# Loading an input already turned, and running a wide projection ahead of the gates

### What is the reference?

```python
xn = rms_norm(x, norm1_g[l])
h = xn @ w_in[l]
qa, ka, va, gdf, gdb, ra, qd, kd, vd = jnp.split(h, split_points, axis=-1)
oa = gla_mixer(qa, ka, va, gdf, gdb, ra, gla_up_f[l], ...)      # 4 heads, gated linear attention
od = dilated_mixer(qd, kd, vd, q_norm_g[l], k_norm_g[l], positions)
mixed = jnp.concatenate([oa, od], axis=-1).astype(x.dtype)
x = x + mixed @ w_out[l]
x = x + peer_ffn(rms_norm(x, norm2_g[l]), ...)
```

### Which lines change?

The host hands in `x` a second time, with the model dimension along partitions (`x_t`). The kernel loads that in four parts and splits it from SBUF; TensorE no longer turns it. The rows of `x` are still loaded, in one transfer, for the norm's squares, into a part of `h` that is free then. Two chunks of the first wide projection now come ahead of the gates, and the steps of the linear attention up to the decays move by half a tick. A copy on ScalarE at the start loads its table.

```diff
 def norm1_beside(...)
+    x_t = shaped(k.x[:, :], KC, T)
+    rows_at = mem.h3[:, :, H_VD - D:H_VD]
-    TICKS = (-AHEAD, -AHEAD, -AHEAD + 0.5, -AHEAD + 0.5)
-    SQUARES = [-AHEAD + 1.5 + 0.5 * b for b in range(4)]
+    TICKS = [-AHEAD + (b + 1) / PER_TICK for b in range(4)]
+    part = lambda b: slice(4 * b, 4 * b + 4)
     def load(sp):
         yield -AHEAD
...
-        for b in range(4):
-            if b == 2:
-                yield TICKS[b]
-            sp.dma_start(k.x3[:, :, cols(b)], x_rows[:, :, cols(b)]).then_inc(x_in[b], 16)
+        for b, tick in enumerate(TICKS):
+            yield tick
+            sp.dma_start(x_t[:, part(b), :], ins["x_t"][:, part(b), :]).then_inc(x_in[b], 16)
+        yield 0.5
+        sp.dma_start(rows_at, ins["x"].rearrange("(t p) d -> p t d", p=P)).then_inc(rows_in, 16)
         yield -AHEAD + 4
         sp.dma_start(k.const[:, FIRST_CONSTS:], ins["consts"][:, FIRST_CONSTS:]).then_inc(const_in, 16)
-    def tensor(pe):
-        yield 0
-        pe.wait_ge(ident_in, 16)
-        for b in range(4):
-            pe.wait_ge(x_in[b], 16)
...
-                    m = pe.transpose(turn_at(kc)[:, t * P:(t + 1) * P], k.x3[:, t, kc * P:(kc + 1) * P], k.c("ident"))
...
+    def pool(gp):
+        yield -AHEAD
+        gp.memset(k.sums[:, 0:1], 0.0).then_inc(table_ready, 1)
     def scalar(act):
+        yield -AHEAD
+        act.wait_ge(table_ready, 1)
+        act.activation(k.sums[:, 1:2], k.sums[:, 0:1], ACT.Copy)
...
-                act.activation(x_hi[:, kc, :], turn_at(kc), ACT.Copy, scale=gain[:, kc:kc + 1]).then_inc(x_high, 1)
-        for b, tick in enumerate(SQUARES):
...
-        yield 0.5
+                act.activation(x_hi[:, kc, :], x_t[:, kc, :], ACT.Copy, scale=gain[:, kc:kc + 1]).then_inc(x_high, 1)
+        yield 1.5
+        act.wait_ge(rows_in, 16)
+        act.activation(rows_at[:, 0, :], rows_at[:, 0, :], ACT.Square, accum_out=mem.ss1[:, 0:1]).then_inc(squared_act, 1)
         act.wait_ge(meaned, 1)
         act.activation(mem.sd1, mem.ms1, ACT.Sqrt).then_inc(rooted, 1)
...
     def vector(dve):
...
-                dve.scalar_tensor_tensor(x_lo[:, kc, :], turn_at(kc), gain[:, kc:kc + 1], x_hi[:, kc, :].bitcast(F32),
+                dve.scalar_tensor_tensor(x_lo[:, kc, :], x_t[:, kc, :], gain[:, kc:kc + 1], x_hi[:, kc, :].bitcast(F32),
                                          ALU.mult, ALU.subtract).then_inc(x_low, 1)
...
+        yield 1.5
+        dve.wait_ge(rows_in, 16)
+        x = rows_at[:, 1, :]
+        dve.tensor_tensor_reduce(x, x, x, 1.0, 0.0, ALU.mult, ALU.add, mem.ss1[:, 1:2]).then_inc(squared_dve, 1)
...
-    for n in range(2):
-        stream.chunks[n].needs = [(x_low, KC // 2 * (n + 1))]
+    for p, parts_in in need_at:
+        stream.chunks[p].needs = [(x_low, parts_in)]
 def gla_beside(...), in its programs of TensorE, ScalarE and VectorE
-        yield 2
+        yield 2.5
...
-        yield 4
+        yield 4.5
 def first_block(...)
-    order = [c for job in (gates, gla, dil) for c in job.in_order()] + out1.in_pairs()
+    order = gla.in_order()
+    order[2:2] = gates.in_order()
+    order += dil.in_order() + out1.in_pairs()
...
-    const_in = norm1_beside(k, mem, beside, stream)
+    const_in = norm1_beside(k, mem, beside, stream, ((0, 2), (1, 4), (2, KC // 2), (3, KC)))
 def lay_out(i)
+    a["x_t"] = np.ascontiguousarray(i["x"][0].T.reshape(KC, P, T).transpose(1, 0, 2))
```

More of the change, by code:

```diff
@@ L636, in __init__ @@
         self.top, self.den = area.take(DIL_H, NT), area.take(2, DIL_H, NT)
-        self.ms1, self.sd1, self.rstd1 = (area.take(NT) for _ in range(3))
+        self.ss1, self.ms1, self.sd1, self.rstd1 = (area.take(NT) for _ in range(4))
         area = Area(x[:, :])
@@ L663, in out_lo, with norm1_beside @@
         return self.act_r[:, at, :]
-def norm1_beside(k, mem, beside, stream, name="norm1"):
-    B, gain, ins = k.banks, k.c("norm1_g"), k.ins
+def norm1_beside(k, mem, beside, stream, need_at, name="norm1"):
+    gain, ins = k.c("norm1_g"), k.ins
     x_hi, x_lo = shaped(k.mix_r[:, :], KC, T), shaped(k.act_r[:, :], KC, T)
[L675 to L678, removed]
-    x_in = [k.sem(f"{name}_x_in{b}") for b in range(4)]
-    cols = lambda b: slice(b * 512, (b + 1) * 512)
-    turn_at = lambda kc: B[(4, 5, 6, 7, 2, 3, 4, 5)[kc // 2]][:, kc % 2 * T:(kc % 2 + 1) * T]
-    TICKS = (-AHEAD, -AHEAD, -AHEAD + 0.5, -AHEAD + 0.5)
-    SQUARES = [-AHEAD + 1.5 + 0.5 * b for b in range(4)]
-    x_rows = ins["x"].rearrange("(t p) d -> p t d", p=P)
+    x_t = shaped(k.x[:, :], KC, T)
+    rows_at = mem.h3[:, :, H_VD - D:H_VD]
+    gain_in, const_in, rows_in, x_high, x_low, squared_act, squared_dve, meaned, rooted, inverted = (
+        k.sem(f"{name}_{n}") for n in ("gain_in", "const_in", "rows_in", "x_high", "x_low", "squared_act", "squared_dve",
+                                       "meaned", "rooted", "inverted"))
+    x_in = [k.sem(f"{name}_x_in{b}") for b in range(4)]
+    table_ready = k.sem(f"{name}_table_ready")
+    TICKS = [-AHEAD + (b + 1) / PER_TICK for b in range(4)]
+    part = lambda b: slice(4 * b, 4 * b + 4)
@@ L686, in load @@
     def load(sp):
         yield -AHEAD
-        sp.dma_start(k.const[:, 0:FIRST_CONSTS], ins["consts"][:, 0:FIRST_CONSTS]).then_inc(ident_in, 16)
-        for b in range(4):
-            if b == 2:
-                yield TICKS[b]
-            sp.dma_start(k.x3[:, :, cols(b)], x_rows[:, :, cols(b)]).then_inc(x_in[b], 16)
+        sp.dma_start(k.const[:, 0:FIRST_CONSTS], ins["consts"][:, 0:FIRST_CONSTS]).then_inc(gain_in, 16)
+        for b, tick in enumerate(TICKS):
+            yield tick
+            sp.dma_start(x_t[:, part(b), :], ins["x_t"][:, part(b), :]).then_inc(x_in[b], 16)
@@ L693, in load @@
+        yield 0.5
+        sp.dma_start(rows_at, ins["x"].rearrange("(t p) d -> p t d", p=P)).then_inc(rows_in, 16)
         yield -AHEAD + 4
         sp.dma_start(k.const[:, FIRST_CONSTS:], ins["consts"][:, FIRST_CONSTS:]).then_inc(const_in, 16)
-    def tensor(pe):
-        yield 0
-        pe.wait_ge(ident_in, 16)
-        for b in range(4):
-            pe.wait_ge(x_in[b], 16)
[L701 to L704, removed]
-                    m = pe.transpose(turn_at(kc)[:, t * P:(t + 1) * P], k.x3[:, t, kc * P:(kc + 1) * P], k.c("ident"))
-                if kc % 2:
-                    m.then_inc(x_turned, 1)
+    def pool(gp):
+        yield -AHEAD
+        gp.memset(k.sums[:, 0:1], 0.0).then_inc(table_ready, 1)
@@ L712, in scalar @@
             if b == 0:
-                act.wait_ge(ident_in, 16)
+                act.wait_ge(gain_in, 16)
+            act.wait_ge(x_in[b], 16)
             for kc in range(4 * b, 4 * b + 4):
-                act.wait_ge(x_turned, kc // 2 + 1)
-                act.activation(x_hi[:, kc, :], turn_at(kc), ACT.Copy, scale=gain[:, kc:kc + 1]).then_inc(x_high, 1)
-        for b, tick in enumerate(SQUARES):
-            yield tick
-            act.wait_ge(x_in[b], 16)
-            act.activation(junk[:, 0, b, :], k.x3[:, 0, cols(b)], ACT.Square, accum_out=k.sums3[:, 0, b:b + 1]).then_inc(squared_act, 1)
-        yield 0.5
+                act.activation(x_hi[:, kc, :], x_t[:, kc, :], ACT.Copy, scale=gain[:, kc:kc + 1]).then_inc(x_high, 1)
+        yield 1.5
+        act.wait_ge(rows_in, 16)
+        act.activation(rows_at[:, 0, :], rows_at[:, 0, :], ACT.Square, accum_out=mem.ss1[:, 0:1]).then_inc(squared_act, 1)
         act.wait_ge(meaned, 1)
@@ L729, in vector @@
             yield tick
+            if b == 0:
+                dve.wait_ge(gain_in, 16)
             for kc in range(4 * b, 4 * b + 4):
                 dve.wait_ge(x_high, kc // 2 * 2 + 2)
-                dve.scalar_tensor_tensor(x_lo[:, kc, :], turn_at(kc), gain[:, kc:kc + 1], x_hi[:, kc, :].bitcast(F32),
+                dve.scalar_tensor_tensor(x_lo[:, kc, :], x_t[:, kc, :], gain[:, kc:kc + 1], x_hi[:, kc, :].bitcast(F32),
                                          ALU.mult, ALU.subtract).then_inc(x_low, 1)
[L734 to L745, removed]
+        yield 1.5
+        dve.wait_ge(rows_in, 16)
+        x = rows_at[:, 1, :]
+        dve.tensor_tensor_reduce(x, x, x, 1.0, 0.0, ALU.mult, ALU.add, mem.ss1[:, 1:2]).then_inc(squared_dve, 1)
+        dve.wait_ge(squared_act, 1)
+        dve.wait_ge(squared_dve, 1)
+        dve.tensor_scalar(mem.ms1, mem.ss1, 1.0 / D, EPS, ALU.mult, ALU.add).then_inc(meaned, 1)
+        yield 2
         dve.wait_ge(rooted, 1)
@@ L750, in norm1_beside @@
     beside.load.append(load)
-    beside.tensor.append(tensor)
+    beside.pool.append(pool)
     beside.scalar.append(scalar)
     beside.vector.append(vector)
-    for n in range(2):
-        stream.chunks[n].needs = [(x_low, KC // 2 * (n + 1))]
+    for p, parts_in in need_at:
+        stream.chunks[p].needs = [(x_low, parts_in)]
     return const_in
```

### Where does the old version spend its time?

One profiled execution on the slowest core, in us unless ns is written; L12 is line 12 of the kernel. 1 busy time (PEld: TensorE's weight loads), 2 busy tenths in 40 slices (PEclk: granted clock), 3 DMA queues, 4 the chain that ended last, 5 costly groups with the idle time before them and its releaser, 6 DMA issues. The chain is left out here.

```text
span 2287.4 us, 21862 instructions
## 1 busy us (share of the span) xinstructions
PE 2055.9 (90%) x8173; PEld 1334.5 (58%) x8173; DVE 1292.9 (57%) x2030; ACT 813.3 (36%) x1767; POOL 267.9 (12%) x267
## 2 busy tenths in 40 slices
PE   8999999989988989877778898899878899999997
PEld 6888888844444444422223344444323898999886
DVE  6555565455555456545556555555645756575555
ACT  6455565222221221212222222122132555355553
POOL 0000000011121121112121112211211000000000
PEclk9999999999999999989999999999999999999999
DMA  7555556499999999999999999999999655466662
GB/s 244 155 167 165 166 196 246 152 417 427 428 427 427 428 427 425 426 427 415 423 412 429 427 428 427 428 422 429 412 429 400 210 157 174 129 204 198 185 198 77
DMA packets 90201, 729.90 MB, mean 319 GB/s; under 512 B 10448, under 2 KB 10704, under 8 KB 53104
## 3 DMA queue, kind: packets, MB, share of 16 engines
q0 software_dynamic: 36864, 536.89, 55.3%
q1 hardware_dynamic: 53232, 191.63, 25.8%
HBM read 724.28 MB, written 4.19 MB: 318 GB/s over the span
## 5 line engine op out<-in xcount | busy, mean ns | idle before, releaser
L1519 PE MATMUL bank<-ring,work 128*128 128x512 f32 x2048 | 965.9, 615 | 193.9 <-ACT work L1600 190.0
L1778 DVE CUSTOM_DVE_ANT_0 ring<-ring,mix_t 128x2048 f32<-128x2048 f32 x256 | 586.9, 2292 | 552.9 <-DMA ring<-in_peer_rows_dram,work 551.1
L1519 PEld LDWEIGHTS bank<-ring,work 128*128 128x128 f32 x2048 | 376.1, 193 | 705.9 <-issue 381.6
L490 DVE TENSOR_TENSOR ring_r<-ring,ring_r 128x1024 fp32r<-128x1024 f32 (+2 forms) x300 | 334.7, 1144 | 296.8 <-ACT ring_r L469 296.4
L1676 POOL DMA_INDIRECT ring<-in_peer_rows_dram,work x256 | 263.9, 1031 | 1491.5 <-PE bank L1519 951.7
L1596 ACT ACTIVATE work<-work 128x1 f32<-128x1 f32 x256 | 51.9, 203 | 950.9 <-DVE work L1778 950.9
L523 PE MATMUL bank<-ring_r,mix_r 128*128 128x512 f32 (+1 forms) x1152 | 364.1, 392 | 0.0
L469 ACT ACTIVATE ring_r<-ring 128x1024 fp32r<-128x1024 f32 (+2 forms) x300 | 289.0, 993 | 170.2 <-DMA ring<-in_w_out_dram 51.4
L523 PE MATMUL bank<-ring_r,act_r 128*128 128x512 f32 (+1 forms) x768 | 268.6, 383 | 0.0
L523 PEld LDWEIGHTS bank<-ring_r,mix_r 128*128 128x128 f32 x1152 | 214.6, 188 | 43.3 <-DVE ring_r L490 1.0
L520 PE MATMUL bank<-act_r,ring_r 128*128 128x256 f32 (+1 forms) x1136 | 217.1, 286 | 0.0
(11 more groups left out here) (402 smaller groups left out, 1243.5 us busy)
## 6 DMA issues: line engine op xcount, KB each, us to landing
ring<-in_w_in_dil_dram SPq DMA_DIRECT2D x72, 512.0 KB, 3.6
ring<-in_w_out_dram SPq DMA_DIRECT2D x64, 512.0 KB, 3.6
ring<-in_w_in_mo_dram SPq DMA_DIRECT2D x48, 384.0 KB, 3.5
h<-in_w_query_dram SPq DMA_DIRECT2D x15, 1024.0 KB, 11.6
ring<-in_w_in_gla_dram SPq DMA_DIRECT2D x24, 512.0 KB, 3.7
ring<-in_w_in_ml_oz_dram SPq DMA_DIRECT2D x24, 512.0 KB, 3.7
h<-in_xa_wkv_dram SPq DMA_DIRECT2D x8, 1024.0 KB, 21.8
ring<-in_w_in_lru_dram SPq DMA_DIRECT2D x16, 512.0 KB, 4.5
```

The costliest lines, as they stand in the source:

```text
L490: dve.tensor_tensor(low(c), raw(c), plain(high(c)), ALU.subtract).then_inc(k.weights_low, 1)
L1519: m = pe.matmul(B[c][:, :], diag[:, d % 2, :], slots[:, d % DEPTH, 1, c * 512:(c + 1) * 512], start=first, stop=last)
L1778: dve.tensor_tensor_reduce(row, row, xn[:, t, :], 1.0, 0.0, ALU.mult, ALU.add, dots[:, p, j:j + 1]) \
```

### What were the times without the change?

| | before |
|---|---|
| time, median of three runs | 2289.19 us |
| span of the profiled execution | 2287.4 us |
| TensorE matmuls busy | 2055.9 us (90%) |
| VectorE busy | 1292.9 us (57%) |
| ScalarE busy | 813.3 us (36%) |
| mean granted TensorE clock | 0.986 of full speed |

### What was predicted before the run?

The prediction took the first 30 us as bound by loads: the fourth chunk 2.3 us later, perhaps another us for the gates' chain, in sum 2 to 3 us. It forecast 2291.3 us, range 2287 to 2295.5 us.

### Faster or slower?

Slower: a run takes 0.55% more time than it did.

| | before | after |
|---|---|---|
| time, median of four runs each | 2288.14 us | 2300.34 us (2299.46 to 2303.63) |
| ratio to before, 95% interval | | 1.0055 [1.0044, 1.0067] |
| span of the profiled execution | 2287.4 us | 2301.8 us |
| mean granted TensorE clock | 0.986 | 0.983 |
| matmul that turns q and k starts | 66.52 us | 79.25 us |

The kernel takes 12.2 us longer. In the traces 12.73 us are made before the matmuls that turn q and k, at tick 8; the last of ScalarE's 24 take-outs of the wide projections (its copies of finished blocks out of PSUM) starts at 347.7 us where it was 334.9, still 12.8 us later. The profiled execution of the kernel after is the slowest of its four, and the two spans differ by 14.4 us; the other 1.6 us come behind that point, and no row here says from what.

A forecast was written before the change was run, and what follows sets the result against it.

The forecast's parts named there:

- the turning of the input on TensorE is not on the path: Start of TensorE's program: the 32 removed matmuls, 5.98 us to before 13.3 us, give no time back.
- the rows of the input, 2.10 MB ahead of the constants: DMA queue: at 412 GB/s these bytes take 5.1 us, so the constants land near 31.5 us instead of 26.45.
- the logits take 1.9 us: TensorE after the constants: one 2.76 us chunk gained beforehand, fourth chunk starts near 33.4 us instead of 31.1, 2.3 later.
- behind the third chunk TensorE has no gap: TensorE's next stages after 28.36 us: steady, so only the start of that stretch counts; 2 to 3 us in all.
- The one us for the gates' chain: Gates' chain after the constants: the next weights also land later, which may cost it another us.
- The other side: Constants nearer 34 us, TensorE restarts at lower clock, gates' chain waits: 2295 us; slower by over 0.2% given 0.23.

### Why was the prediction wrong?

The main cause: the larger part of the 12.2 us, about 7 us, comes from the order of steps. At tick 4, now 4.5, TensorE sums the decays and leaves the sums, the tails, in two PSUM banks, from which VectorE copies them. At tick 5 TensorE runs 16 small matmuls, the half sums, which write into one of these banks and so wait for the copies. The change moved the copies half a tick later on VectorE and left the half sums at tick 5. In VectorE's program the copies then stand behind a weight split that needs ScalarE's half, and ScalarE first takes out of PSUM the block whose last chunk TensorE runs just ahead of the half sums. The chain is 1.36 us of take-out, 1.04 and 1.23 us of splits and 1.28 us of copies; it runs from 53.10 to 57.86 us, and TensorE stands for 4.18 us of that. With the half sums put one tick later and nothing else, the changed kernel took 2292.59 us instead of 2300.34; with the new order and ticks alone, and not a byte more to load, the kernel before took 2295.95 us instead of 2289.14. The rest, about 5 us, is the load: with the input loaded turned, and the order and ticks of before, the kernel took 2294.58 us. No run moved the copies alone or gave the half sums another bank, so what these would bring is not shown.

A rule fits this: the Trainium skill, TensorE: Matmul & The Clock Gate, section "Architectural detail: the array is 16× 32×32, not 1× 128×128", says that ScalarE and VectorE work through their queues strictly first in, first out. The trace agrees: the tails' matmuls had ended by 51.00 us, and the copies began at 56.58 us, behind the split that stood ahead of them.

Point by point:

- That the turning of the input on TensorE is not on the path: right for this change, no time came back. With the input loaded turned, and the order and ticks of before, the kernel took 5.4 us more than before. It holds only while the constants come late. With the new order and the rows cut to a sixteenth the logits began at 24.74 us, with the new order and the input still turned on TensorE at 29.89 us, 5.15 us later, both with hardly a wait. Even so the two kernels took the same time, 2296.07 and 2295.95 us: of the 5.15 us 2.66 were left at the half sums and 1.38 at the turning of q and k.
- That the rows of the input, 2.10 MB ahead of the constants, make these land 5.1 us later, near 31.5 us: the mechanism was right and the size a little high: the logits began at 29.97 us where they did at 26.45, 3.5 us later. With only a sixteenth of the rows loaded they began at 24.74 us, with hardly a wait, and the kernel took 4.3 us less.
- That the logits take 1.9 us, so that the fourth chunk of the wide projection starts near 33.4 us, 2.3 us later than before: it started at 33.34 us, 2.09 us later, but by two errors that cancel, which is luck: the constants came sooner, and the logits took 3.37 us (29.97 to 33.34), because TensorE had stood 4.57 us and came back at the lower clock. That clock went on into the fourth chunk, which took 4.63 us (33.34 to 37.97) instead of 2.73 (31.25 to 33.98).
- That behind the third chunk TensorE has no gap, so that what counts is when this steady stretch begins, with perhaps one more us because the next weights also land later, 2 to 3 us in all: this is the step that failed. From the fourth chunk on I treated TensorE's program as shifted whole, and did not set each moved step against what it now stands behind on the other engines. From the fourth chunk to the half sums the kernel took 17.09 us before (31.25 to 48.34) and 24.58 after (33.34 to 57.92): 7.49 us more, of which 4.18 are the wait at the half sums, 1.90 the slower fourth chunk and 0.99 the wait for the decays. From there to the turning of q and k it took 18.18 us before (48.34 to 66.52) and 21.33 after (57.92 to 79.25): 3.15 us more, with no further wait, at a granted clock of 0.50 until 64.06 us. With the 2.09 us of the fourth chunk's start (31.25 to 33.34) that makes the 12.73 us. The one us for the gates' chain has the size of the wait for the decays, but late weights are not shown as its cause: with a sixteenth of the rows that wait was 2.23 us.
- The other side, as I had named it (the constants nearer 34 us, a restart at a lower clock, and the gates' chain waiting behind later weights, 2295 us), had the clock right and the cause of the wait wrong, and 2300.34 us lies above it too: the constants came sooner than predicted, and the wait at the half sums is the same 4.18 us whether the rows come in whole, come in by a sixteenth or come in only once, to be turned.

What a wait costs beyond itself is the clock. After the wait at the half sums the matmuls of 512 columns start 427 ns apart, three in 1.28 us (62.78 to 64.06), against 227 ns at full clock (three in 0.68 us, 41.38 to 42.06). The Trainium skill, TensorE: Matmul & The Clock Gate, section "Part 1: The HAM clock gate (the "warmup" mystery)", says that the half clock is the resting state, that activity releases it, and gives 426.7 ns for this size; the trace agrees with that figure. At full clock it gives 215.7 ns, and the 227 ns here, each matmul with a weight load of its own, are above it.

### What carries over to other kernels?

When a step of a software pipeline is moved, write down, for every engine, what it now stands behind in that engine's program, and follow that chain back to the engine that will wait. Here the chain began with the waiting engine's own last piece of work, and the wait was 4.18 us with each of the three loads that were tried. Ask also whether the waiting step needs the late result or only the PSUM bank in which it stands. Price a wait on TensorE with the slow stretch behind it: 4.18 us cost 7.3 us here (4.18 and 3.15). A large transfer put ahead of a small one that the critical engine waits for has its price added to that wait: with a sixteenth of the rows ahead of the constants the kernel took 4.3 us less. No run put the rows behind the constants, or cut them and moved the half sums together.

### What was not expected of the hardware?

The price of a wait does not follow its length alone (each figure is from one execution). The logits and the chunk behind them take 4.80 us at full clock. They took 8.00 us after a wait of 4.57 us in the changed kernel, 7.89 us after one of 3.92 us with the input loaded turned and the old order, and 8.99 us after one of only 3.50 us with the half sums a tick later, where the granted clock was 0.55 from 30 to 40 us. Behind the same wait of 4.18 us the stretch from the half sums to the turning of q and k took 21.33 us with all the rows and 22.62 with a sixteenth, against 18.18 at full clock. After a wait of 2.23 us, with a sixteenth of the rows loaded, the granted clock was 1.00 from 40.00 to 43.20 us, and the wait cost no more than itself.
